# Rounded halves and remainders of a weight block in two operations of 1024 columns instead of four of 512

## What was changed

`split_hi` and `split_lo` keep their calls, but only those with an even q do anything: ACT's call with q = 0 or 2 rounds 1024 columns and adds 2 to `w_hi_ok`; DVE's waits for both quarters, subtracts 1024 columns and adds 2 to `w_lo_ok`. Calls with q = 1 or 3 are empty. What PE and SyncE wait for is unchanged. `early_hi` and `early_lo`, the early phase's own splits, are untouched.

```diff
--- before.py
+++ after.py
@@ -1304,8 +1304,9 @@
                     if it * m + n0 < 2:
                         act.wait_ge(proj_e, (7, 7 + NB_E)[n0])
                     wait(act, proj, it * m + (n0 - 1))
-                c = slice(q * 4 * P, q * 4 * P + 4 * P)
-                f(w_hi[r][:, c], w_raw[r][:, c], ACT.Copy).then_inc(w_hi_ok, 1)
+                c = slice(q * 4 * P, q * 4 * P + 8 * P)
+                if q % 2 == 0:
+                    f(w_hi[r][:, c], w_raw[r][:, c], ACT.Copy).then_inc(w_hi_ok, 2)
 
@@ -1721,10 +1722,12 @@
             def split_lo(n0, m, it, q):
 
                 r = w_ring(n0)
-                dve.wait_ge(w_hi_ok, it * (4 * m) + (4 * n0 + q + 1))
-                c = slice(q * 4 * P, q * 4 * P + 4 * P)
+                if q % 2 == 1:
+                    return
+                dve.wait_ge(w_hi_ok, it * (4 * m) + (4 * n0 + q + 2))
+                c = slice(q * 4 * P, q * 4 * P + 8 * P)
                 V.tensor_tensor(w_lo[r][:, c], w_raw[r][:, c], w_hi[r][:, c].bitcast(F32), ALU.subtract)\
-                    .then_inc(w_lo_ok, 1)
+                    .then_inc(w_lo_ok, 2)
```

## What the kernel has to compute

```python
def reference(...):
    cond = jax.nn.silu(c)
    for layer in range(DEPTH):                                   # DEPTH = 2
        mod = cond @ ada_w[layer] + ada_b[layer]
        shift, scale, gate = jnp.split(mod[:, None, :], 3, axis=-1)
        h = rms_norm(x, norm_w[layer]) * (1.0 + scale) + shift
        if layer % 2 == 0:
            y = even_mixer(h, ev_w_in[i], ev_w_out[i], ...)      # proj = h @ w_in; differential attention, gated delta rule; y @ w_out
        else:
            y = odd_mixer(h, od_w_in[i], od_w_out[i], od_sinks[i])  # proj = h @ w_in; window attention; (o * silu(z)) @ w_out
        x = x + gate * y
    return rms_norm(x, final_norm_w)
```

## Where the time went without the edit

| | |
|---|---|
| Median of 3 runs | 1793.39 us (1792.45 to 1793.79) |
| The profiled execution's own time | 1793.36 us |
| Its span | 1791.5 us |
| TensorE matmul (PE) busy | 1756.2 us, 98% |
| VectorE (DVE) busy | 1207.6 us, 67% |
| ScalarE (ACT) busy | 679.1 us, 38% |
| DMA, share of 16 engines, main queue | 41.4% |
| `split_lo`, 504 operations on DVE | 336.5 us |
| `split_hi`, 504 operations on ACT | 291.0 us |

### One profiled run, no edit

How to read it: one execution, slowest core, us unless ns; L and a number is a source line. 1 busy time by engine, 2 the same in 40 slices (tenths; PEclk the granted TensorE clock), 3 DMA queues, 4 the chain that set the end, 5 groups by cost and what they waited for, 6 DMA issues and landing times.

```text
span 1791.5 us, 29072 instructions
## 1 busy us (share of the span) xinstructions
PE 1756.2 (98%) x11736; PEld 1407.9 (79%) x11736; DVE 1207.6 (67%) x2412; ACT 679.1 (38%) x1505; POOL 7.2 (0%) x14
## 2 busy tenths in 40 slices
PE   7999999999999999999998999999999999999997
PEld 3668787888878787888876888788888888888887
DVE  4876677685858676765858766747777777783333
ACT  4334344343535353443535322423332333253221
POOL 0000000000000000000000000000000000000001
PEclk9999999999999999999999999999999999999999
DMA  9983333333333433233332777343333333324332
GB/s 384 368 338 127 138 107 124 118 130 121 118 116 118 145 109 125 106 112 139 108 119 102 278 239 243 117 147 142 112 121 134 130 118 113 142 83 153 118 120 104
DMA packets 56085, 268.08 MB, mean 150 GB/s; under 512 B 6280, under 2 KB 7944, under 8 KB 35728
## 3 DMA queue, kind: packets, MB, share of 16 engines
q1 hardware_dynamic: 55952, 266.23, 41.4%
HBM read 257.28 MB, written 8.93 MB: 149 GB/s over the span
## 4 chain that ended last, share of the span: by engine, by line
PE 94%; DMA 3%; DVE 2%; SPq 0%; ACT 0%; issue 0%; DVEq 0%; ACTq 0%
PE psum L700 26%; PE psum L702 24%; PE psum L701 24%; DMA ada_x<-in_ada_first 2%; PE psum L739 1%; PE psum L1164 1%; PE psum L740 1%; PE psum L741 1%; PE psum L973 1%; PE psum L992 1%; PE psum L1191 1%; PE psum L717 1%; PE psum L1177 1%; PE psum L851 1%; DMA x_in<-in_ada_first 1%; PE psum L872 1%
## 5 line engine op out<-in xcount | busy, mean ns | idle before, releaser
L700 PE MATMUL psum<-mov_hi,w_hi 128*128 128x512 f32 x1952 | 785.0, 402 | 1.3 <-DVE w_lo L1726 0.8
L702 PE MATMUL psum<-mov_hi,w_lo 128*128 128x512 f32 x1952 | 761.7, 390 | 0.0
L701 PE MATMUL psum<-mov_lo,w_hi 128*128 128x512 f32 x1952 | 760.6, 390 | 0.0
L700 PEld LDWEIGHTS psum<-mov_hi,w_hi 128*128 128x128 f32 x1952 | 366.6, 188 | 87.2 <-issue 12.0
L702 PEld LDWEIGHTS psum<-mov_hi,w_lo 128*128 128x128 f32 x1952 | 366.4, 188 | 79.1
L701 PEld LDWEIGHTS psum<-mov_lo,w_hi 128*128 128x128 f32 x1952 | 367.2, 188 | 68.1
L1726 DVE TENSOR_TENSOR w_lo<-w_raw,w_hi 128x512 fp32r<-128x512 f32 x504 | 336.5, 685 | 100.7 <-ACT w_hi L1308 100.1
L1308 ACT ACTIVATE w_hi<-w_raw 128x512 fp32r<-128x512 f32 x504 | 291.0, 621 | 11.5 <-PE psum L702 10.9
L1742 DVE SCALAR_TENSOR_TENSOR ada_acc<-ada_t,silu_c,ada_acc 128x512 f32<-128x512 f32 x240 | 178.8, 745 | 9.3 <-DMA ada_t<-in_ada_late 2.1
L1645 ACT ACTIVATE pr<-pr,st 128x128 f32<-128x128 f32 x128 | 49.7, 389 | 119.6 <-DVE st L2338 119.6
L1599 ACT ACTIVATE osq<-res 128x512 f32<-128x512 f32 x28 | 17.7, 633 | 203.3 <-DVE res L2256 203.2
(11 more groups left out here) (379 smaller groups left out, 1820.5 us busy)
## 6 DMA issues: line engine op xcount, KB each, us to landing
w_raw<-in_w_pack SPq DMA_DIRECT2D x126, 1024.0 KB, 4.8
ada_t<-in_ada_late SPq DMA_DIRECT2D x128, 512.0 KB, 5.6
x_in<-in_ada_first SPq DMA_DIRECT2D x14, 1024.0 KB, 8.2
w_raw<-in_w_early SPq DMA_DIRECT2D x8, 896.0 KB, 9.8
ada_t<-in_ada_first SPq DMA_DIRECT2D x7, 1024.0 KB, 7.4
ada_x<-in_ada_first SPq DMA_DIRECT2D x7, 1024.0 KB, 11.1
res<-in_x_t SPq DMA_DIRECT2D x4, 1024.0 KB, 7.8
xr<-in_x_t SPq DMA_DIRECT2D x16, 256.0 KB, 3.7
```

The costliest lines, as they stand in the source:

```text
L700: mm(PJ[r], w_hi[r][:, ks], mov_hi[:, kt], start=(j == 0), stop=False)
L701: mm(PJ[r], w_hi[r][:, ks], mov_lo[:, kt], start=False, stop=False)
L702: ins = mm(PJ[r], w_lo[r][:, ks], mov_hi[:, kt], start=False, stop=(j == KC - 1))
```

## Expected

PE, busy in 98% of the span, was taken to bound the kernel. 3 x 0.53 + 0.22 - 0.4 + 1.2 = +2.6 us on 1793.36 us gave 1796.0 us; own range 1794.9 to 1797.5, 8-in-10 range 1793.0 to 1799.5 us.

## Timing with the edit

The edit hardly moved the run time (+0.24%).

| | before | changed |
|---|---|---|
| Median (11 runs each) | 1792.41 us (1789.37 to 1793.79) | 1797.02 us (1792.75 to 1798.65) |
| Ratio, 95% interval | | 1.0024 (1.0017 to 1.0032) |
| Profiled execution, span | 1793.36, 1791.5 us | 1796.60, 1794.8 us |

The changed kernel is slower by 0.24%, about 4.3 us (the two medians are 4.6 us apart). So the true value lies about where the prediction drew its line between "slower" and "no change", at 3.6 us.

The account below looks back on a forecast made before the run.

Parts of the forecast that it names:

- The forecast: Whole kernel: PE gets first quarters later in three short stretches, +2.6 us, to 1796.0 us; chance 0.55.
- the third output block of layer 1: Behind the end of layer 1: PE has about one pair's time of work left, so 0, at most +0.5 us.
- Price of an operation: Splits everywhere: one operation of 1024 columns takes 1.219 us on DVE and 1.052 us on ACT.
- Savings in busy time: 252 pairs on each engine: 38 us less busy time on DVE and 48 us less on ACT.
- Most of the program: nothing: Heads and layer 1's groups 0 to 2: zero; 0.3 us delay of combine stays below 0.47 us of slack.
- The last tail, +1.6 us: End of layer 0: three places where PE waits or is exactly on time, each 0.53 us later.
- The seam, -0.2 us: Between the layers: square 0.22 us later, a wait in the norm's loop gone for -0.4 us.
- End of layer 1, +1.2 us: Maxima and exponentials 0.53 us later, then the relay, ACT's pair then DVE's before PE gets anything: +1.2 us.
- hidden: Rival: PE's starts less tight than read, or saved time pulls the chains forward; 1793.4 us, chance 0.22.
- Slower, the relay in each head: Rival: 0.49 us more in each of 7 heads, +3.4 us beside the sum, 1799.4 us; chance 0.18.
- Faster: Rival: lighter DVE catches up in the three stretches, PE's waits of 4.4 us disappear; 1789.0 us, chance 0.05.
- The rule of the Trainium skill: Breaking up instructions may end work sooner where Scalar and Vector are unsaturated; by it this opposite change makes the kernel slower.

Follow-up runs that it names:

- e2: Kernel before, with the two quarters of a pair made one behind the other where the pair stands, on both engines; 1.0003 of before.
- e3: Changed kernel with quarters in eight blocks (output blocks, keys and values) and pairs in the other 118; 0.9994 of before.
- e6: Changed kernel with DVE's second pair of each block in the heads made in eight operations of 128 columns; single run 1794.43 us.
- e9: The kernel before, run and profiled again as a control; 1.0000 of before.
- e4: Kernel before with pairs in eight blocks alone (output blocks, keys and values), quarters elsewhere; 1.0017 of before.
- e5: Kernel before with one operation of 2048 columns per block in eight blocks, quarters elsewhere; single run 1810.0 us.
- e8: The changed kernel again, unaltered, in a second set of runs; 1.0017 of before, about 3.0 us slower.

## Afterwards

### Why the prediction was right or wrong

- **The forecast**, +2.6 us, was right in sign and in mechanism, and too small. The medians say +4.6 us, the place sum of the profile 4.1 us, and 3.4 us where the transfer is early. By the prediction's own line of 3.6 us the first set of runs (4.3 us) is "slower", to which it gave 0.25, and the second (3.0 us) "no change", to which it gave 0.70. 1797.02 us lies in the forecast's own range, in part by luck: the range reaches so far up by dearer operations and the third output block of layer 1, while the operations cost what was forecast, that block cost 0.15 us, and two places of which the prediction says nothing made up the rest.
- **Price of an operation**: 1.219 and 1.052 us stand against 1.220 and 1.049. The Trainium skill, page "VectorE: DVE Perf Modes", section "The TRN2 errata — SBUF-src ops pay a fixed extra latency per instruction", gives (N + 151)/0.96 ns for a float32 `tensor_tensor` add. For N = 1024 that is an estimate of 1.224 us; the subtraction measured here, 1.220 us, agrees with it.
- **Savings in busy time**: 38 and 48 us were predicted, 19.5 and 26.9 us measured. Successive operations overlap by 0.09 and 0.10 us (two quarters in a row take 1.28 us on DVE, not 1.37), so durations added up overstate what was there. As neither engine is the bound, it had no effect on the time. For the same reason what stands behind a pair that replaces two quarters in a row is not 0.15 us earlier, but 0.08 (e2 against the changed kernel at combine).
- **"Most of the program: nothing"** holds, by 0.0 us in heads and groups and by e3. But its working was off twice. From the end of combine to PE's load the rows have 0.52 us before and 0.32 after (ends at 246.12 and 245.51, loads at 246.64 and 245.83), so the delay was 0.2 us, not 0.3. And e6 shows that 0.42 us of slack were left after it, where the load row gives 0.27. So it held by more than was known.
- **The last tail, +1.6 us**: 1.57 us, by the forecast at each of the three places. At the third, 979.5, this is in part chance: the trace it was read from was 0.2 us late there, and against e9 it is 0.7 us, DVE's 0.53 and the rest from DVE waiting for ACT's pair.
- **The seam, -0.2 us**: -0.27 us. The gain of 0.4 with the wait's end was 0.5.
- **End of layer 1, +1.2 us**: 1.28 us, 0.53 for the maxima at 1600.4 and 0.75 for the relay at 1602.3. The third output block behind it was put at 0, at most 0.5; it is 0.15.
- **The sum was short by two terms**, the missed step of the prediction. The third block of keys and values (1164.1, +0.56 us in each run with pairs there) appears nowhere in it: I went through the places where PE waits in the trace of before, and this one had 0.53 us of slack and no wait. It was a relay, whose 0.96 us the prediction has for the end of layer 1 and for its slower rival. The fourth output block (+0.72 and +0.75 us in two of the four profiles with pairs there, 0 in the others) does not appear either. It had 1.2 us of slack against 0.96, so 0 would have been right for it but for the late transfer.
- **The rivals**: "hidden" fell, since e4 shows the steps in time and trace. "Slower, the relay in each head" fell (0.0 us in the heads); that a delay of combine can reach PE in each head is real, as e6 shows. "Faster" fell: the 2.5 us stayed.
- **The rule of the Trainium skill** on breaking up instructions (page "Perfetto Trace Analysis", section "Optimizing Scalar/DVE Operations") is borne out by these runs, and e3 and e4 add where it counts: in 8 of 126 blocks.

### What to carry to other kernels

An operation that feeds the bounding engine costs by what waits for its first part; merging costs the added length where it is just in time, and the sum over all engines of the chain where each hands on to the next, less the slack that was there. Look for such places not among the waits but among the starts with less slack than the whole relay's delay (a wait says that there is no slack, its absence says nothing), and read slack from the instruction that really needs the result, not from a row that groups several. Where every engine's program is fixed, compare the n-th matmul of one trace with the n-th of the other: here it gave the same step in repeated profiles to within 0.02 us at most places, where a ratio of medians is known to 0.1%, some 1.8 us. Check the trace that serves as the base against a second one of the same kernel, as a transfer that came late in it (979.5) puts an error into every step at that place.

### What the runs showed of the hardware

- The granted clock of TensorE fell to its lower level (0.5, 1.2 GHz) around the end of waits of 2.3 to 2.9 us, from 0.5 us before it to 1.4 us after it, and not each time (7 of 11 profiles at the wait of 944.8; not behind the wait of 3.2 us at 982.87 in e5), and behind none of the changed kernel's new waits, of 1.3 us or less. Each matmul of 512 columns then starts 0.43 us behind the last instead of 0.23 (947.11 and 947.54 above). The Trainium skill, page "TensorE: Matmul & The Clock Gate", section "Wait — 56ns, not 53.3ns?", gives 0.427 us for the lower level, with which these rows agree, and 0.216 us for the higher, where this kernel's are 0.227. In e8 it cost 1.9 us, in e9, with the same wait, 0.1, since PE's next wait absorbed it.
- The transfer of ada_t ahead of the fourth output block came in one of two times, 6.4 to 7.0 or 8.1 to 8.3 us behind its issue, with nothing between, whatever the kernel. Why is open; it was not looked into.
- Eight operations of 128 columns in a row took 1.70 us on DVE, the same columns in one 1.22 us.
